# Normalised rows of the second block, with two tiles in the chain and rows scaled by ScalarE

**Trace summary.** One profiled execution on the slowest core, in us unless ns is written; L12 is line 12 of the kernel. 1 busy time (PEld: TensorE's weight loads), 2 busy tenths in 40 slices (PEclk: granted clock), 3 DMA queues, 4 the chain that ended last, 5 costly groups with the idle time before them and its releaser, 6 DMA issues. The chain is left out here.

```text
span 1774.5 us, 21721 instructions; the slowest of 8 cores (1758.8 to 1774.5 us)
## 1 busy us (share of the span) xinstructions
PE 1588.7 (90%) x8665; PEld 1336.4 (75%) x8665; DVE 1041.3 (59%) x1567; ACT 579.3 (33%) x876; POOL 301.6 (17%) x319
## 2 busy tenths in 40 slices
PE   2999999999999979799997787999999667679997
PEld 2788886577777769788886786888888656569996
DVE  4654622157978207543442885899998378445544
ACT  4632222212111117443432542233323242344333
POOL 0111010101010114011220673111111235000000
PEclk9999999999999989899998999999999888889999
DMA  8823334245545240544424332222222670535552
GB/s 226 279 71 112 75 64 113 101 156 179 172 155 178 76 150 1 172 118 126 124 79 135 114 119 62 66 72 90 87 91 69 184 243 26 162 131 180 195 194 72
DMA packets 97604, 222.71 MB, mean 126 GB/s; under 512 B 28168, under 2 KB 52760, under 8 KB 92496
## 3 DMA queue, kind: packets, MB, share of 16 engines
q1 hardware_dynamic: 82528, 174.55, 31.0%
q0 software_dynamic: 14976, 46.77, 8.9%
HBM read 183.53 MB, written 37.76 MB: 125 GB/s over the span
## 5 line engine op out<-in xcount | busy, mean ns | idle before, releaser
L113 PE MATMUL fc_ps<-fc_x_hi,fc_w_hi 128*128 128x512 f32 x768 | 306.1, 399 | 10.4 <-DVE fc_x_lo L126 10.4
L113 PE MATMUL fc_ps<-fc_x_lo,fc_w_hi 128*128 128x512 f32 x768 | 300.8, 392 | 0.0
L113 PE MATMUL fc_ps<-fc_x_hi,fc_w_lo 128*128 128x512 f32 x768 | 300.8, 392 | 0.0
L2181 DVE SCALAR_TENSOR_TENSOR mc_acc<-mc_ps,mc_taps,mc_acc 128x488 f32<-128x488 f32 (+2 forms) x324 | 216.5, 668 | 16.8 <-DVEq L2186 7.2
L113 PEld LDWEIGHTS fc_ps<-fc_x_hi,fc_w_hi 128*128 128x128 f32 x768 | 145.3, 189 | 68.7 <-issue 36.2
L113 PE MATMUL mc_ps<-m_h_hi,mc_w_hi 128*128 128x512 f32 (+1 forms) x480 | 171.8, 358 | 11.8 <-DVE mc_w_lo L126 6.8
L113 PE MATMUL mc_ps<-m_h_lo,mc_w_hi 128*128 128x512 f32 (+1 forms) x480 | 170.8, 356 | 0.0
L113 PE MATMUL mc_ps<-m_h_hi,mc_w_lo 128*128 128x512 f32 (+1 forms) x480 | 170.6, 355 | 0.0
L113 PEld LDWEIGHTS fc_ps<-fc_x_hi,fc_w_lo 128*128 128x128 f32 x768 | 145.3, 189 | 31.1
L113 PEld LDWEIGHTS fc_ps<-fc_x_lo,fc_w_hi 128*128 128x128 f32 x768 | 145.4, 189 | 28.9
L113 PEld LDWEIGHTS mc_ps<-m_h_hi,mc_w_hi 128*128 128x128 f32 x480 | 91.3, 190 | 26.1 <-DVE mc_w_lo L126 7.2
(11 more groups left out here) (387 smaller groups left out, 3307.2 us busy)
## 6 DMA issues: line engine op xcount, KB each, us to landing
m_place<-in_w_ada_dram SPq DMA_DIRECT2D x24, 1024.0 KB, 6.2
m_shared<-in_w_mix_dram SPq DMA_DIRECT2D x40, 512.0 KB, 4.2
ff_wg<-in_w_gate_dram SPq DMA_DIRECT2D x22, 512.0 KB, 4.5
ff_wg<-in_w_up_dram SPq DMA_DIRECT2D x22, 512.0 KB, 5.3
ff_wd<-in_w_down_dram SPq DMA_DIRECT2D x22, 512.0 KB, 3.6
st_xc<-s_xbc SPq DMA_DIRECT2D x17, 640.0 KB, 9.3
m_x_rows<-in_w_mix_dram SPq DMA_DIRECT2D x20, 512.0 KB, 3.9
s_xbc<-mc_acc POOLq DMA_DIRECT2D x40, 256.0 KB, 2.7
```

Of the source, the lines that this page charges most:

```text
L113: mm = nc.tensor.matmul(to, left[x], right[y], start=(first and p == 0), stop=(last and p == 2))
L2181: last = nc.vector.scalar_tensor_tensor(out=to[:, :, lo:hi], in0=of[:, :, lo + k - half:hi + k - half], scalar=taps[:, t, k:k + 1], in1=to ...
```

**Timings so far.**

- median of 3 runs: 1776.87 us (1773.36 to 1896.95)
- profiled execution, its time: 1776.2 us
- its span, the slowest core's: 1774.5 us
- span of the 8 cores: 1758.8 to 1774.5 us
- mean granted TensorE clock: 0.957 to 0.964 of full speed
- TensorE busy over the span: 90%
- VectorE, ScalarE, GpSimd busy: 59%, 33%, 17%
- stage of the change, first to last instruction: 966.9 to 1090.7 us
- its projections: first of tile 0, of tile 1, of tile 17: 986.7, 990.6, 1082.0 us
- 1030 to 1050 us: TensorE, VectorE, ScalarE, GpSimd busy: 18.12, 18.13, 10.35, 14.32 us
- next stage: first transfer, first matmul: 1093.8, 1096.2 us

**Task.**

```python
hc = modulate(rms_norm(ctx, g_pre_mix[l]), sm_c, cm_c)     # 256 context rows
hx = modulate(rms_norm(x, g_pre_mix[l]), sm_x, cm_x)       # 2048 rows of the first block's output
p = h @ w_in
u_f, z, rest = p[..., :F_WIDTH], p[..., F_WIDTH:XBC_OFF], p[..., XBC_OFF:]
...
yf = jnp.fft.fft2(ug, axes=(1, 3), norm='ortho').real      # of u_f
```

**Patch.** The tile that is scaled and squared is three ahead of the one projected (two before), and the tile that is turned two ahead (one before). From tile 3 on, ScalarE scales the rows and VectorE keeps only the reciprocal. The sum of folded rows comes behind the projection instead of ahead of it. GpSimd gathers behind the addition and the fold. The mixed rows go to another buffer, `y_kept`, and no engine waits in this stage for their store; the next stage waits for it ahead of one memset on GpSimd that writes the same memory. The matmuls that do nothing but keep TensorE awake are 16, 16 and 4, spread before and after the first two turns (16 and 12 before).

```diff
--- before.py
+++ after.py
@@ -1609,12 +1609,12 @@
 def normed_rows_and_projections(nc, x2, row_index, ctx, h_hi, h_lo, norm_cols, w_rows, waves, over_c, dt_raw,
-                                y_t, ident, x, wt, w_mix):
-    NX = 3
+                                y_t, y_stored, ident, x, wt, w_mix):
+    NX, AHEAD = 3, 3
     CH = LT // P
     NP = FW + 2 * HEADS
     PAIRS = TILES // 2
@@ -1644,10 +1644,11 @@
...
+        y_kept = x[:, NX - 1, D // 2:]
...
@@ -1689,8 +1690,7 @@
             sp.wait_ge(mix_in, 16 * len(MIX_FIRST))
             sp.wait_ge(kept_y, KF)
             for k in range(KF):
-                sp.dma_start(y_t[k, :, :], xn[:, 0, k * OWN:(k + 1) * OWN]).then_inc(stored, 16)
-            sp.wait_ge(stored, 16 * KF)
+                sp.dma_start(y_t[k, :, :], y_kept[:, k * OWN:(k + 1) * OWN]).then_inc(y_stored, 16)
         @block.gpsimd
         def _(pool):
@@ -1715,15 +1715,15 @@
             for t in range(1, NX):
                 gather(t)
             for t in range(CH):
-                if 0 < t and t + NX < CH - 1:
-                    gather(t + NX)
                 pool.wait_ge(placed, t + 1)
                 nc.gpsimd.tensor_tensor(raw[:, t % 2, :, :], raw[:, t % 2, :, :], over(b[:, kind(t), :, None], (P, KD, P)), ALU.add)\
                   .then_inc(shifted, 1)
-                if t == 0:
-                    gather(NX)
-                if t >= 4 and t % 2 == 0:
-                    fold((t - 4) // 2)
+                if t >= 5 and t % 2:
+                    fold((t - 5) // 2)
+                if t + NX + 1 < CH:
+                    for r in ((NX, NX + 1) if t == 0 else (t + NX + 1,)):
+                        if r < CH - 1:
+                            gather(r)
             fold(PAIRS - 1)
         @block.scalar
@@ -1736,7 +1736,7 @@
                 act.wait_ge(*arrived(t))
                 if t >= 2:
                     act.wait_ge(turned, t - 1)
-                    act.wait_ge(inverted, t - 1)
+                    act.wait_ge(scaled, t - 1)
                 nc.scalar.activation(xn[:, t % 2, :], x[:, t % NX, :], ACT.Square, accum_out=stat[:, t % 2, 0:1])\
                   .then_inc(squared, 1)
                 act.wait_ge(squared, t + 1)
@@ -1761,27 +1761,38 @@
                     act.wait_ge(w_in[k], 16)
                     nc.scalar.activation(w_hi[:, k, :], w_at(k), ACT.Copy).then_inc(w_his, 1)
+            def scale_rows(t):
+                act.wait_ge(inverted, t + 1)
+                nc.scalar.activation(xn[:, t % 2, :], x[:, t % NX, :], ACT.Copy, scale=stat[:, t % 2, 2:3]).then_inc(scaled, 1)
             root(0)
             weights(range(WR))
             root(1)
             weights(range(WR, KD))
+            round_off(0)
+            root(2)
             for t in range(CH):
-                if 0 < t < CH - 2:
-                    root(t + 2)
-                round_off(t)
-                if t == 0:
-                    root(2)
+                if t + AHEAD < CH:
+                    root(t + AHEAD)
+                if t + 1 < CH:
+                    round_off(t + 1)
                 if t:
                     keep_u(t - 1)
+                if t + AHEAD < CH:
+                    scale_rows(t + AHEAD)
             keep_u(CH - 1)
         @block.vector
         def _(dve):
             nc.vector.memset(eps[:, :], EPS).then_inc(eps_set, 1)
-            def scale_rows(t):
+            def invert(t):
                 dve.wait_ge(rooted, t + 1)
                 nc.vector.reciprocal(stat[:, t % 2, 2:3], stat[:, t % 2, 1:2]).then_inc(inverted, 1)
+            def scale_rows(t):
+                invert(t)
                 dve.wait_ge(inverted, t + 1)
                 nc.vector.tensor_scalar(xn[:, t % 2, :], x[:, t % NX, :], stat[:, t % 2, 2:3], None, ALU.mult).then_inc(scaled, 1)
@@ -1813,14 +1824,18 @@
             weights_lo(range(WR // 2, WR))
             scale_rows(1)
             weights_lo(range(WR, KD))
+            rest(0)
+            scale_rows(2)
             dve.wait_ge(w_los, KD)
+            place(1)
             for t in range(CH):
                 if t + 2 < CH:
-                    scale_rows(t + 2)
-                rest(t)
+                    place(t + 2)
+                if t + AHEAD < CH:
+                    invert(t + AHEAD)
                 if t + 1 < CH:
-                    place(t + 1)
+                    rest(t + 1)
             dve.wait_ge(summed, PAIRS)
             dve.wait_ge(los, CH)
@@ -1829,10 +1844,10 @@
                 nc.vector.tensor_copy(g[:, k, :].rearrange("p (r f q) -> p q r f", r=2, q=2),
                                       psg[k][:, :].rearrange("p (q r f) -> p q r f", q=2, r=2)).then_inc(kept_g, 1)
-            dve.wait_ge(turned, CH)
+            dve.wait_ge(scaled, CH)
             for k in range(KF):
                 dve.wait_ge(mixed, k + 1)
-                nc.vector.tensor_scalar(xn[:, 0, k * OWN:(k + 1) * OWN], psu[k][:, 0:OWN], SCALE, None, ALU.mult).then_inc(kept_y, 1)
+                nc.vector.tensor_scalar(y_kept[:, k * OWN:(k + 1) * OWN], psu[k][:, 0:OWN], SCALE, None, ALU.mult).then_inc(kept_y, 1)
         @block.tensor
         def _(pe):
@@ -1870,14 +1885,17 @@
             keep_awake(nc, psu[0][:, 0:P], ident, 16)
             turn(0)
+            keep_awake(nc, psu[0][:, 0:P], ident, 16)
+            turn(1)
+            keep_awake(nc, psu[0][:, 0:P], ident, 4)
             for t in range(CH):
-                if t + 1 < CH:
-                    turn(t + 1)
+                if t and t + 2 < CH:
+                    turn(t + 2)
+                project(t, PAIRS - 1 if t == CH - 1 else None)
                 if t == 0:
-                    keep_awake(nc, psu[0][:, 0:P], ident, 12)
+                    turn(2)
                 if t >= 4 and t % 2 == 0:
                     sum_waves((t - 4) // 2)
-                project(t, PAIRS - 1 if t == CH - 1 else None)
             pe.wait_ge(tc_in, 16)
             pe.wait_ge(kept_g, KF)
@@ -1890,7 +1908,7 @@
                 mm.then_inc(mixed, 1)
-def mixer_columns(nc, d, h_hi, h_lo, wt, spare, dt_raw, weights, decay_totals, ident, ones):
+def mixer_columns(nc, d, h_hi, h_lo, wt, spare, dt_raw, weights, decay_totals, y_stored, ident, ones):
@@ -2207,8 +2225,10 @@
         def _(pool):
             nc.gpsimd.memset(tri[:, :, :], 1.0).then_inc(filled, 1)
+            nc.gpsimd.memset(gap[:, :, :], 0.0).then_inc(filled, 1)
+            pool.wait_ge(y_stored, 16 * KF)
             nc.gpsimd.memset(cols[:, :, :, :], 0.0).then_inc(filled, 1)
-            nc.gpsimd.memset(gap[:, :, :], 0.0).then_inc(filled, 1)
             pool.wait_ge(filled, 3)
             for i, (sign, base) in enumerate(((1, 0), (-1, 0), (-1, -1), (1, -1))):
                 nc.gpsimd.affine_select(out=tri[:, i, :], in_=tri[:, i, :], compare_op=ALU.is_ge, fill=0.0, base=base,
...
```

More of the change, by code:

```diff
@@ L1646, in normed_rows_and_projections @@
         wave_in = [m.sem(f"wave_in{i}") for i in range(2)]
+        y_kept = x[:, NX - 1, D // 2:]
         (eps_set, ab, squared, rooted, inverted, scaled, turned, placed, shifted, his, los, w_his, w_los, proj, kept_u, folded, summed,
-         kept_g, mixed, kept_y, stored) = (m.sem(n) for n in (
+         kept_g, mixed, kept_y) = (m.sem(n) for n in (
             "eps_set", "ab", "squared", "rooted", "inverted", "scaled", "turned", "placed", "shifted", "his", "los", "w_his",
-            "w_los", "proj", "kept_u", "folded", "summed", "kept_g", "mixed", "kept_y", "stored"))
+            "w_los", "proj", "kept_u", "folded", "summed", "kept_g", "mixed", "kept_y"))
         block = m.block()
@@ L3041, in program @@
         with Mem(nc, "m2") as m2:
+            y_stored = m2.sem("y_stored")
             dt_raw, weights, decay_totals = (m2.sb(n, P, CH, H2) for n in ("dt_raw", "weights", "decay_totals"))
@@ L3048, in program @@
                 normed_rows_and_projections(nc, d["s_x2"], row_index, d["ctx_2"][0], h_hi, h_lo, norm_cols, d["w_row_2"],
-                                            d["waves"], d["over_c"], dt_raw, d["s_y2"], ident, x_rows, wt, d["w_mix_2"])
-                mixer_columns(nc, d, h_hi, h_lo, wt, x_rows[:, 2, :], dt_raw, weights, decay_totals, ident, ones)
+                                            d["waves"], d["over_c"], dt_raw, d["s_y2"], y_stored, ident, x_rows, wt, d["w_mix_2"])
+                mixer_columns(nc, d, h_hi, h_lo, wt, x_rows[:, 2, :], dt_raw, weights, decay_totals, y_stored, ident, ones)
             y_hi, y_lo = m2.sb_r("y_hi", P, OWN_CH, KD, P), m2.sb_r("y_lo", P, OWN_CH, KD, P)
```

**Effect.** The edit saved 0.9% of the run time.

The changed kernel takes 1759.37 us in the median of 4 executions (1757.49 to 1760.38). Its ratio to the kernel before, which ran beside it, is 0.991 with a 95% interval from 0.9886 to 0.9934: 0.9% faster, about 16 us. (In some executions the cores of one die or of both ran at a lower granted clock and took longer, as in two of the four of before, whose median is 1836.91 us; the ratios here leave such executions out.)

What follows compares the result with a forecast made beforehand. The prediction took TensorE in the changed stage to be paced by its suppliers. It summed 10 us of waits and 3 us at the stage's end, with the start unchanged, to 13 us: 1763 us, range 1757 to 1771 us.

Steps and rivals of the forecast that it cites:

- With a second tile in the chain, TensorE should set the pace.: Projections of the changed stage: with suppliers at about 3 to 4.1 us a tile, TensorE, needing about 5, becomes the limit.
- The wait for the low parts comes from a chain: Projections before the change: TensorE's 7.9 us of waits come from one tile's chain, with 5.1 us of VectorE work.
- I count 10 of the 12.3 us as won.: Projections: of TensorE's waits for low parts (7.9 us) and GpSimd's folded rows (4.4 us), 10 us would go.
- 5 us a tile for TensorE alone: Projections: TensorE's own need per tile, taken as the 5.7 us pace less its 12.3 us of waits over 16 tiles.
- The stage's end, 3 us for the store of the mixed rows: From issuing the stores to the next stage's first transfer: without the wait, after 0.8 us of issuing, 3 us less.
- The start stays, as the second tile's chain is no shorter.: Start of the changed stage: less warming work, but an equally long chain for the second tile, so no time won.
- The strongest way to end slower: Changed stage: ScalarE's squares await a late gather and delay rounding; 6.3 us a tile, 10 us lost, 3 returned, 1783 us.
- The sum.: Whole kernel: the terms add up to 13 us won, all ahead of a serial rest of the kernel.

**Why the prediction was right in direction and wrong in its terms.**

**The cause of the gain.** The kernel became 0.9% faster (ratio 0.991, 0.9886 to 0.9934) mainly because the way from first to last projection of the stage fell from 100.1 to 88.3 us. Before, each tile had to pass a closed path through VectorE, GpSimd and ScalarE before VectorE took up the next, 5.74 us a tile; with tiles turned (made columns by TensorE) two ahead this path is open, and TensorE projects with hardly a break, 4.83 us a tile. Two parts of the change are needed for it together. With ScalarE's scaling alone the stretch took 97.4 us, with two tiles in the chain and VectorE's scaling 101.3 us.

**"With a second tile in the chain, TensorE should set the pace."** Right. VectorE's placing of tiles (its multiplication of the turned rows by a column vector) now waits for TensorE for 24.4 of 60 us, and TensorE's waits for low parts and folded rows, 12.3 us before, are 0.5 us.

**The wait for the low parts comes from a chain with 5.1 us of VectorE's work a tile (scaling 2.42, low part 1.48, placing 1.21).** This step failed as a reason. Moving the 2.4 us of scaling to ScalarE, and nothing else, moved the kernel by a ratio of 0.9982 (0.9962 to 1.0003). What set the pace was a ring: VectorE's placing, GpSimd's addition, ScalarE's rounding and VectorE's low part, 1.21 + 1.90 + 1.06 + 1.28 = 5.45 us when the scaling was gone, closed because VectorE formed the low part of a tile ahead of placing the next. The scaling lay in the 3 us in which VectorE waited for addition and rounding anyway; it cost the ring only what it lengthened GpSimd's folding of rows for the Fourier sums, which held every second low part (1.78 us, 1.34 without the scaling). GpSimd's pass belonged to the sum and VectorE's scaling did not. VectorE's load becomes the limit only once the ring is open: with two tiles in the chain and VectorE scaling, VectorE was busy 55.56 of 60 us. The waits for folded rows, 4.4 us, were no part of the ring, in which VectorE's placing never waited for TensorE (idle 0.0 before it); the move of their sum behind the projection was not tested alone.

**"I count 10 of the 12.3 us as won."** This term of the sum was mis-sized. On the slowest cores it took 96.1 us from the start of the second projection to the last matmul of the last, and now takes 80.4: 15.7 us won. A pair of tiles took 11.48 us and takes 9.65, 1.83 less, though the two waits of a pair, one for a low part and one for folded rows, were recorded as 0.59 and 0.69 us. The rest, 0.27 us a break, is no wait in the records. In a stream a matmul starts every 0.13 us while 0.29 us are recorded for it, so the listed idle time begins only at the recorded end of the last one, 0.16 us late; and the matmul behind the first one after a break starts 0.24 us after it and not 0.13 (kernel before, core 3):

```profile
1025.01 0.40 PE L113 MATMUL n_psu<-n_w_hi,m_h_hi 128*128 128x280 f32 x1 [0.59 <-DVE m_h_lo L126]
1025.25 0.29 PE L113 MATMUL n_psu<-n_w_lo,m_h_hi 128*128 128x280 f32 x1
1025.38 0.29 PE L113 MATMUL n_psu<-n_w_hi,m_h_lo 128*128 128x280 f32 x1
```

For sixteen breaks that is an estimate of 4.3 us beyond the 12.3; of these 16.6 us the changed kernel keeps one break (0.5 us and the 0.27) and loses about 1.1 us to a lower clock, so the estimate fits the 15.7 us within some 1 us and not better. The forecast's 5 us a tile for TensorE alone, worked out from the same waits, is 4.83.

**The stage's end, 3 us for the store of the mixed rows that is no longer waited for.** Mis-sized. The gap from the last mixing matmul to the next stage's first matmul fell by 1.6 us in the median; putting the wait for the store back into the changed kernel restored 1.5 us of it. The forecast took the whole time from the stores to the next stage's first transfer, 3.8 us, less 0.8 of issuing, as won. But 1 us of it stays: without the wait the stores are issued until 1073.73 us and the next stage's first transfer starts at 1074.78.

**The start stays, as the second tile's chain is no shorter.** Nearly right in size and incomplete in its reason. The first projection comes 2.7 us earlier, but on the slowest cores the second starts 24.5 us into the stage where it was 23.7, and this 0.8 us is lost. The second tile's chain is indeed hardly shorter: its low part was there at 23.1 us (23.5 before). The second projection stands, however, behind the turn of the fourth tile, and that turn waits 2.6 us for ScalarE's first scaling, on every core. Changed kernel, core 0 (VectorE's low part of the second tile, ScalarE's scaling of the fourth, its turn, the second projection's first matmul):

```profile
986.79 1.20 DVE L126 TENSOR_TENSOR m_h_lo<-n_raw,m_h_hi 128x1024 fp32r<-128x1024 f32 x1
...
986.91 1.15 ACT L1766 ACTIVATE n_xn<-m_x_rows,n_stat 128x1024 f32<-128x1024 f32 x1 [0.60 <-DVE n_stat L1791]
...
988.11 1.68 PE L1859 MATMUL n_ps<-all_ident,n_xn 128*128 128x128 f32 x8 [2.57 <-ACT n_xn L1766]
...
989.44 0.58 PE L113 MATMUL n_psu<-n_w_hi,m_h_hi 128*128 128x280 f32 x1
```

The low part ended at 987.99 us, 1.45 us before the projection that needed it.

**The strongest way to end slower** (rounding held up behind squares that wait for a gather, 1783 us) did not come about: in the stretch from the second projection on ScalarE waited 0.7 us for data, once.

**The sum.** Forecast 13 us, measured in the profiled cores 15.7 + 2.0 - 0.8 = 16.9 us, less 0.7 us in the stages ahead of it and behind it: 16.2 us of span. The time of 1759.37 us lies in the range of 1757 to 1771 us and 3.6 us under the 1763 us. The term of the projections was 5.7 us too small, those of the end and the start 1.0 and 0.8 us too large, so the errors partly cancel; as the reason for the main wait was wrong, that the total comes so near is in part luck.

**What to carry to other kernels.**

Before an engine's work is moved, find out whether it stands in the path that closes on itself or in the shadow of it: add up one round, across engines and in each engine's program order, and compare it with the pace. Opening a ring by reordering needs the producer to be that much ahead: with placing merely put ahead of the low part, and tiles still turned one ahead, a worse ring closed through TensorE (6.69 us a tile). And count a break in a stream of matmuls as its recorded wait plus the overlap that is lost, here about 0.27 us each.

**What the runs showed of the hardware.**

The same pass over 128x1024 values took very different times depending on what GpSimd did. VectorE's scaling took 0.75 us at the stage's start, where GpSimd was idle, and 2.42 us beside the addition; the addition took 1.90 us, and 2.87 us beside the forming of a low part. In these two pairs the pass that is held is the later one. First the kernel before, core 3, then the changed one, core 0 (timeline: start, us, engine, operation):

```profile
1020.71 1.90 POOL L1721 TENSOR_TENSOR n_raw<-n_raw,all_norm_cols 128x1024 f32<-128x1024 f32 x1 [0.40 <-DVE n_raw L1792]
1020.73 2.42 DVE L1786 TENSOR_SCALAR n_xn<-m_x_rows,n_stat 128x1024 f32<-128x1024 f32 x1
```

```profile
1010.34 1.20 DVE L126 TENSOR_TENSOR m_h_lo<-n_raw,m_h_hi 128x1024 fp32r<-128x1024 f32 x1
...
1010.43 2.87 POOL L1719 TENSOR_TENSOR n_raw<-n_raw,all_norm_cols 128x1024 f32<-128x1024 f32 x1 [0.99 <-DVE n_raw L1803]
```

In the first pair the addition began 0.02 us earlier and kept its 1.90 us, and the scaling ended 0.54 us after it. In the second the low part began 0.09 us earlier and kept its 1.20 us, and the addition was 0.97 us longer. The Trainium skill, in "SBUF — State Buffer", section "Who interferes with whom", says that VectorE's scalar passes in a two-port mode, and its passes with two inputs in SBUF, exclude GpSimd, and that the one issued first keeps the ports for its whole instruction. Both pairs agree. A third does not, by the order in which its passes began: with two tiles in the chain and VectorE scaling, every second scaling began 0.27 us ahead of the addition, while a gather of GpSimd was under way, and it was held all the same, for 2.74 us, while the addition kept its 1.91 (core 3):

```profile
1009.37 0.95 POOL L1701 DMA_INDIRECT m_x_rows<-s_x,row_index  x1
...
1010.07 2.74 DVE L1795 TENSOR_SCALAR n_xn<-m_x_rows,n_stat 128x1024 f32<-128x1024 f32 x1
...
1010.34 1.91 POOL L1719 TENSOR_TENSOR n_raw<-n_raw,all_norm_cols 128x1024 f32<-128x1024 f32 x1
```

A gather alone does not hold it: at 980.74 us of the kernel before, beside a gather from 980.48 to 981.61, the scaling took 0.75 us. Why the scaling lost in the third pair stays open. The changed kernel still has a meeting, now at the cost of GpSimd's addition, and it doesn't reach TensorE, which waits 0.5 us for low parts; GpSimd was busy 64.85 of 78 us.

TensorE's clock fell behind the one wait that the change brought, on seven of eight cores. The turn of the fourth tile waits 2.6 us for ScalarE's first scaling; busy time by stretch around it, changed kernel, core 0 (the column behind GpSimd's is the granted clock):

```profile
985.00:989.00 4.00, 1.43 (x11) 1.20 (x10) 2.42 (x3) 3.15 (x4) 3.28 (x3) 0.93 0.45 151
989.00:991.00 2.00, 2.00 (x11) 2.00 (x10) 1.18 (x2) 1.53 (x5) 1.71 (x2) 0.50 0.03 8
991.00:994.00 3.00, 3.00 (x22) 3.00 (x22) 1.24 (x3) 2.49 (x4) 2.87 (x1) 0.85 0.49 175
```

With the clock at 0.50, the lower level of 1.2 GHz, for part of it, the 24 matmuls of the second projection took 4.43 us where 3.33 are usual. Core 3 had the same wait and kept 1.00. It alone has projections of 87.2 us; the other seven, whose mean granted clock from 980 to 996 us is 0.89, have 88.3 to 88.5. With the store waited for, which leaves this part of the kernel as it is, four cores kept 1.00 from 976 to 996 us and had projections of 87.1 to 87.2 us, and four had 0.91 and 88.2 to 88.4. So the fall costs 1.1 us, and the runs don't show why it spares some cores.
